# A hybrid residual block on one core: attention in steps of head pairs, triangle sums in fp32r, and half of the adaLN product in another stage

## The chip, the core and the metric

One core of a Trainium2 chip runs the whole block as one program. The metric is the time on the device in microseconds, median of the runs. Engines: TensorE (PE, with its weight loads PEld), VectorE (DVE), ScalarE (ACT), GpSimd (POOL), and SyncE (SP), which here issues most DMAs.

## What is computed

x is 1024 tokens by 1024 channels, fp32. The part that matters, cut from the reference:

```python
mod = cond @ w_ada[l] + b_ada[l]          # shift1, scale1, gate1, shift2, scale2, gate2
h = rms_norm(x, norm1_g[l]) * (1 + scale1) + shift1
proj = h @ w_in[l]
# stick-breaking attention, 8 heads of 64, for each query block and all keys up to it:
z = einsum('bhqd,bhkd->bhqk', q, k) * dh ** -0.5
strict = s_pos < t_pos
log_beta = log_sigmoid(z)
log_keep = where(strict, log_beta - z, 0.0)
after = cumsum(log_keep, axis=3, reverse=True) - log_keep
a = where(strict, exp(log_beta + after), 0.0)
o = einsum('bhqk,bhkd->bhqd', a, v)
# merge of the two branches, then output projection and the second norm
merged = sigmoid(g_sb) * (o_sb @ w_branch_sb[l]) + sigmoid(g_hg) * (o_hg @ w_branch_hg[l])
x = x + gate1 * (merged @ w_out[l])
h2 = rms_norm(x, norm2_g[l]) * (1 + scale2) + shift2
```

Behind that come a router over 64 experts, a shared expert and the routed experts, which take the second half of the time and which the change leaves alone.

## The kernel before

The program writes its TensorE work out as one list of jobs (line 261 on). Each job fills one PSUM bank of a ring of six and is emptied by the engine that `emptier` names; all engines walk the same list in order, and semaphores count jobs filled and emptied. The order of the list is the order of the work.

**Attention.** A step is (head pair hp, query half g of 512 tokens, key block j, head hh). There are 4 pairs, two query halves, key blocks from the diagonal down to 0 (4 for g = 0, 8 for g = 1), two heads: 96 steps. A step's tile is 128 keys by 512 - c0 queries, where c0 cuts off the queries before the key block: widths 128, 256, 384, 512 on the four diagonal blocks, then 512. For step m the list has a z job (keys times queries, contraction over 64 partitions, line 647), an s job (line 654) and an o job (values times weights, 64 output partitions, line 663), with z three steps ahead of s and o three steps behind it (LAG_S, LAG_O = 3, 3).
Between them: ScalarE makes log(1 + exp(-|z|)) in three passes (Abs, Exp, Ln, line 932); VectorE makes -log_keep (`a_nlk`, line 1337, masked on diagonal blocks, line 1341) and log_beta (`a_lb`, line 1343); TensorE sums -log_keep over the keys behind each key in the block, with the triangle `later` in fp32, and adds, with `ones`, the running sum of the blocks already passed, which GpSimd keeps in `run` (line 1549); VectorE subtracts the total from log_beta (line 1349); ScalarE takes the exponential into `a_p`; GpSimd masks it on diagonal blocks (line 1556).

**adaLN.** The first third of mod is needed at the start. The other four sixths (gate1, shift2, scale2, gate2: 4096 columns in eight blocks of 512) are made in the attention: after the subtraction of every s job VectorE does one slice of 8 per block, a sum over 8 slices of w_ada times a column of silu(c) (lines 1357 and 1360); then TensorE sums over the partitions with `ones` (job a2) and VectorE adds the bias (line 1365). Weights come as 2 MB per block, into region `a2_w`.

**Merge.** For each of 8 output columns dc and two halves of tokens four jobs: bs, bh (branch projections, 4 fp32 products each), gs, gh (gates, 24 fp32r products each, on high and low parts). The last column does its gates first. ScalarE makes the high parts of the gate weights and VectorE the low parts (line 1249) at the start of each column; ScalarE takes the sigmoid, VectorE multiplies (line 1371), GpSimd adds (line 1561). SyncE loads the weights of column dc + 2 when the last gate job of dc is filled, and behind the last of them `w_out` (line 492), x again, the router and the shared expert.

## Time and profile before

| what | before |
| --- | --- |
| median of 3 runs | 2763.67 us (2760.54 to 2765.81) |
| profiled execution, span | 2760.2 us |
| PE busy | 2623.7 us (95%) |
| DVE busy | 1632.1 us (59%) |
| ACT busy | 1077.0 us (39%) |
| POOL busy | 654.6 us (24%) |
| chain that ended last | PE 88%, DVE 4%, POOL 3%, issue 2% |

The span is that of one profiled execution; the runs that are timed lie within 6 us around it. A busy PE is not a PE at its peak: an fp32 product is two records (passes), an fp32r product one, and a record outlasts the slot that it takes. What an instruction costs an engine that is never idle is the distance from its start to the next start.

### The profile page before, as it was taken

How to read it: one execution, taken by the hardware profiler on the slowest of the kernel's cores; microseconds unless marked ns; L12 is line 12 of the kernel's file. 1: busy time of each engine (PE TensorE's matmuls, PEld its weight loads, DVE VectorE, ACT ScalarE, POOL GpSimd, SP SyncE). 2: the span in 40 equal slices, each digit the busy share in tenths (PEclk: the TensorE clock that was granted, in tenths of full speed). 3: DMA queues.
4: the chain of work that ended last, by engine and by line, in shares of the span. 5: the costliest groups of instructions: out<-in, count | busy, mean ns of one | idle time of the engine just before them, and what ended most of it. 6: DMA issues, size and time to landing. Idle time of an engine off the chain costs nothing.

```text
span 2760.2 us, 33115 instructions
## 1 busy us (share of the span) xinstructions
PE 2623.7 (95%) x9360; PEld 1610.4 (58%) x9360; DVE 1632.1 (59%) x2378; ACT 1077.0 (39%) x1616; POOL 654.6 (24%) x848
## 2 busy tenths in 40 slices
PE   4999999989999999899949999999999999999998
PEld 3445545533333666645416777777677777777775
DVE  6022244477775111123637778777777778777786
ACT  3012133256665111011005555554555555555553
POOL 0000000034442000011372333333333333333332
PEclk9998998889999999999979999999999999999999
DMA  7010010021111111221228988889889856756565
GB/s 276 8 31 15 16 31 23 0 92 61 62 61 54 46 46 46 91 104 46 68 95 264 277 235 219 228 249 314 263 248 275 217 140 165 229 119 153 138 159 150
DMA packets 241389, 366.92 MB, mean 133 GB/s; under 512 B 21104, under 2 KB 189040, under 8 KB 233648
## 3 DMA queue, kind: packets, MB, share of 16 engines
q1 hardware_dynamic: 202464, 265.63, 28.4%
q0 software_dynamic: 38864, 100.52, 17.9%
q8 instruction: 34, 0.56, 0.1%
q14 instruction: 27, 0.22, 0.0%
HBM read 539.94 MB, written 75.69 MB: 223 GB/s over the span
## 4 chain that ended last, share of the span: by engine, by line
PE 88%; DVE 4%; POOL 3%; issue 2%; ACT 1%; DMA 1%; SPq 0%; POOLq 0%; DVEq 0%; ACTq 0%
PE ps L565 82%; PE ps L755 4%; POOL slot_table L1579 3%; PE ps L772 1%; DVE tmp L1082 1%; DMA region<-in_w_ada 0%; ACT region L829 0%; DVE h_low L1244 0%; POOL tmp L1549 0%; PE ps L713 0%; DVE tmp L1042 0%; POOL region L1556 0%; DVE tmp L1041 0%; DVE region L1088 0%; DVE gate_parts L1249 0%
## 5 line engine op out<-in xcount | busy, mean ns | idle before, releaser
L565 PE MATMUL ps<-region 128*128 128x512 f32 (+8 forms) x3496 | 1418.2, 555 | 18.7 <-DVE region L1279 7.0
L565 PEld LDWEIGHTS ps<-region 128*128 128x128 f32 (+2 forms) x3496 | 603.0, 192 | 700.8 <-issue 630.7
L565 PE MATMUL ps<-gate_up_parts,rows_high 128*128 128x512 f32 x2032 | 680.4, 416 | 3.0 <-DVE rows_low L1443 3.0
L1452 DVE TENSOR_TENSOR gate_up_parts<-gate_up,gate_up_parts 128x1024 fp32r<-128x1024 f32 x512 | 591.5, 1218 | 3.4 <-ACT gate_up_parts L1006 3.3
L1006 ACT CAST gate_up_parts<-gate_up 128x1024 fp32r<-128x1024 f32 x512 | 498.8, 1056 | 59.4 <-DMA out_rows<-region 39.0
L829 ACT ACTIVATE region<-ps 128x256 f32<-128x256 f32 (+4 forms) x275 | 122.8, 448 | 911.8 <-PE ps L565 902.7
L565 PEld LDWEIGHTS ps<-gate_up_parts,rows_high 128*128 128x128 f32 x2032 | 382.7, 188 | 136.2 <-issue 59.8
L565 PE MATMUL ps<-gate_up_parts,rows_low 128*128 128x512 f32 x1016 | 399.1, 393 | 0.0
L1613 POOL DMA_INDIRECT out_rows<-region,tmp x127 | 225.9, 1778 | 384.7 <-DVE region L1436 306.0
L1436 DVE SCALAR_TENSOR_TENSOR region<-ps,tmp,region 128x512 f32<-128x512 f32 x254 | 190.7, 751 | 170.9 <-PE ps L565 170.9
L565 PEld LDWEIGHTS ps<-gate_up_parts,rows_low 128*128 128x128 f32 x1016 | 191.1, 188 | 41.6
L829 ACT ACTIVATE region<-region 128x512 f32<-128x512 f32 (+4 forms) x316 | 167.3, 545 | 62.7 <-DVE region L1349 32.3
L1443 DVE TENSOR_TENSOR rows_low<-ps,rows_high 128x512 fp32r<-128x512 f32 x256 | 165.0, 685 | 32.9 <-ACT rows_high L996 32.9
L565 PE MATMUL ps<-h_high,gate_parts 128*128 128x512 f32 x512 | 167.7, 404 | 10.7 <-DVE gate_parts L1249 10.7
L755 PE MATMUL ps<-ident,region 128*128 128x128 f32 x1024 | 136.4, 276 | 41.8 <-DMA region<-h_rows,tmp 41.8
L996 ACT CAST rows_high<-ps 128x512 fp32r<-128x512 f32 x256 | 137.6, 589 | 72.5 <-PE ps L755 72.4
L1371 DVE TENSOR_TENSOR tmp<-tmp,ps 128x512 f32<-128x512 f32 x32 | 22.0, 687 | 239.1 <-ACT tmp L829 203.6
L1599 POOL DMA_INDIRECT region<-h_rows,tmp x128 | 135.4, 1058 | 110.2 <-POOL tmp L1596 108.5
L1543 POOL COPY tmp<-region 128x128 f32<-128x128 f32 x64 | 19.8, 309 | 586.7 <-DVE region L1341 562.7
L755 PEld LDWEIGHTS ps<-ident,region 128*128 128x128 f32 x1024 | 126.4, 194 | 42.7 <-issue 42.6
L1596 POOL COPY tmp<-tmp 128x1 int32 (+1 forms) x128 | 24.4, 191 | 403.3 <-PE ps L755 403.3
L565 PEld LDWEIGHTS ps<-h_high,gate_parts 128*128 128x128 f32 x512 | 97.6, 191 | 34.9 <-issue 15.0
(212 smaller groups left out, 1756.9 us busy)
## 6 DMA issues: line engine op xcount, KB each, us to landing
gate_up<-in_w_e_gate SPq DMA_DIRECT2D x128, 1024.0 KB
gate_up<-in_w_e_up SPq DMA_DIRECT2D x128, 1024.0 KB
region<-in_w_e_down SPq DMA_DIRECT2D x127, 1024.0 KB
region<-in_w_ada SPq DMA_DIRECT2D x12, 2048.0 KB, 9.3
region<-in_w_in SPq DMA_DIRECT2D x36, 512.0 KB, 4.2
region<-in_x SPq DMA_DIRECT2D x16, 512.0 KB, 14.9
out_rows<-region SPq DMA_DIRECT2D x9, 512.0 KB, 2.6
region<-in_w_in SPq DMA_DIRECT2D x2, 2048.0 KB, 22.5
```

The lines of the kernel that those rows point to most:

```text
L565: return pe.matmul(o, l, r, start=start, stop=stop, skip_group_check=skip)
L755: last = pe.transpose(ps[kh][:, P * q:P * q + P], xg[b][:, 4 * kh + q:D:KD], ident[:, :])
L772: last = pe.transpose(ps[4][:, P * k:P * k + P], e_a[b][:, k:FE:2], ident[:, :])
L829: return act.activation(out_, in_, func, **kw)
L996: act.copy(xg_hi[b][:, 4 * kh:4 * kh + 4, :], ps[kh][:, :].rearrange("p (k t) -> p k t", k=4)).then_inc(xt_hi, 1)
L1006: act.copy(gu_hi[b][:, 2 * q:2 * q + 2, :], e_gu[b][:, 2 * q:2 * q + 2, :]).then_inc(w_hi, 1)
L1436: dve.scalar_tensor_tensor(e_y[b][:, sl], ps[5 + half][:, :], gate, gate2b[:, sl], ALU.mult, ALU.mult).then_inc(y_sb, 1)
L1443: dve.tensor_tensor(xg_lo[b][:, 4 * kh:4 * kh + 4, :], ps[kh][:, :].rearrange("p (k t) -> p k t", k=4), xg_hi[b][:, 4 * kh:4 * kh + 4, :]. ...
L1452: dve.tensor_tensor(gu_lo[b][:, ks, :], e_gu[b][:, ks, :], gu_hi[b][:, ks, :].bitcast(F32), ALU.subtract).then_inc(w_lo, 1)
L1579: pool.indirect_dma_start(out=tab_d, out_offset=bass.IndirectOffsetOnAxis(ap=rowi[:, s:s + 1], axis=0), in_=pay[:, s, :], in_offset=None). ...
L1599: pool.indirect_dma_start(out=xg[b], out_offset=None, in_=h2_d, in_offset=bass.IndirectOffsetOnAxis(ap=gat_idx[b].bitcast(U32), axis=0), b ...
L1613: pool.indirect_dma_start(out=out, out_offset=bass.IndirectOffsetOnAxis(ap=sca_idx[b].bitcast(U32), axis=0), in_=e_y[b], in_offset=None, c ...
```

## The change

Attention in steps of head pairs (48 in place of 96). z and o jobs hold one product for each of the two heads; z goes into two banks of a pair (banks 0 and 1 or 2 and 3, by turns), s into banks 4 and 5. Elementwise work takes both heads in one instruction of up to 1024 elements, over two PSUM banks. -log_keep is split into a high part (GpSimd, a cast to fp32r) and a low part (VectorE), and the triangle is multiplied with both in fp32r. The total over passed blocks stays in PSUM over a turn: before the triangle of block m the rest of block m-1 (`upto_r` = ones - later) is added, so the bank then holds the sum of all later keys. The running sum on GpSimd goes. The diagonal mask is no longer a product after the exponential: VectorE adds -1e9 (`unseen`) to log_beta. o lags by one step, s comes ahead of z in each round.
The adaLN slices leave the attention: VectorE does one after each of the 64 merge jobs, from a ring of two slices of 256 KB that SyncE loads between the weights of the columns; the a2 jobs stand in the middle of the next column, and the last one behind the merge.

The diff, cut:

```diff
-LAG_S, LAG_O = 3, 3
+LAG_S, LAG_O = 3, 1
+        n_hi = [part(2 * BANK * r, 2, BANK, of=keep_high) for r in range(3)]
+        a_nlk = [part(A_HG + 3072 + 2 * BANK * r, 2, BANK) for r in range(3)]
+        n_lo = [part(2 * BANK * r, 2, BANK, of=keep_low) for r in range(3)]
+        a_lb = [part(A_HG + 6144 + 2 * BANK * r, 2, BANK) for r in range(4)]
-        a2_w = part(A_W, KD, BANK)
+        a2_w = [part(A_HG + 7168 + BANK * r, BANK) for r in range(2)]
...
         for m in range(-LAG_S, NS + LAG_O):
+            if 0 <= m < NS:
+                job("s", m)
             if m + LAG_S < NS:
                 job("z", m + LAG_S)
-            if 0 <= m < NS:
-                job("s", m)
-                if m % A2_STEPS == KD + 1:
-                    job("a2", m // A2_STEPS)
             if m >= LAG_O and m - LAG_O < NS:
                 job("o", m - LAG_O)
...
-            for kind, half in order:
+            for i, (kind, half) in enumerate(order):
                 job("mg", kind, dc, half)
+                if i == 3 and dc:
+                    job("a2", dc - 1)
+        job("a2", KD - 1)
...
+            def load_ada_slices(b):
+                for k in range(KD):
+                    u = KD * b + k
+                    if u >= 2:
+                        sp.wait_ge(a2_slice, u - 1)
+                    c0 = 2 * D + BANK * b
+                    sp.dma_start(a2_w[u % 2], ada_v[:, k, c0:c0 + BANK]).then_inc(a2_in[u % 2], 16)
...
-            sp.wait_ge(a2_slice, 8 * KD)
+            wait_filled(sp, "pj", *chunks[-1], 1)
             load_merge(0)
...
             load_merge(1)
-            for dc in range(2, KD):
-                wait_filled(sp, "mg", "gh", dc - 2, 1)
-                load_merge(dc)
+            sp.dma_start(part(A_HG + 8192, 4 * D), b_ada[0:1, 2 * D:6 * D].to_broadcast([P, 4 * D])
+                         ).then_inc(bada_in, 16)
+            for dc in range(KD):
+                load_ada_slices(dc)
+                if dc + 2 < KD:
+                    wait_filled(sp, "mg", "gh", dc, 1)
+                    load_merge(dc + 2)
 
             wait_filled(sp, "mg", "gh", KD - 1, 1)
...
                 elif kind == "s":
                     m = j[1]
-                    hp, g, jb, hh, q, c0, diag = steps[m]
-                    pe.wait_ge(nlk_ready, m + 1)
-                    last = mm(pb[:, c0:BANK], later[:, :], a_nlk[m % 4][:, c0:BANK], True, True)
+                    hp, g, jb, q, c0, diag = steps[m]
                     if q:
-                        r0 = c0 + P if diag else 0
-                        pe.wait_ge(run_ready, m - 1)
-                        last = mm(pb[:, r0:BANK], ones[:, :], run[hh][q % 2][:, r0:BANK], False, True, True)
+                        r0, r = steps[m - 1][4], (m - 1) % 3
+                        for hh in range(2):
+                            for n_ in (n_hi, n_lo):
+                                mm(ps[4 + hh][:, r0:BANK], upto_r, n_[r][:, hh, r0:BANK], False, False, True)
+                    pe.wait_ge(nlo_ready, m + 1)
+                    for hh in range(2):
+                        mm(ps[4 + hh][:, c0:BANK], later_r, n_hi[m % 3][:, hh, c0:BANK], q == 0, False, True)
+                        last = mm(ps[4 + hh][:, c0:BANK], later_r, n_lo[m % 3][:, hh, c0:BANK], False, True, True)
...
+            def stick_weights(m):
+                p = a_lb[m % 4][:, :, steps[m][4]:BANK]
+                act.wait_ge(s_read, m + 1)
+                A(p, p, ACT.Exp).then_inc(p_ready, 1)
...
                 elif kind == "z":
                     m = j[1]
-                    c0 = steps[m][5]
-                    e = a_e[m % 2][:, c0:BANK]
+                    c0 = steps[m][4]
+                    e, z = a_e[m % 2][:, :, c0:BANK], ps_pair[m % 2][:, :, c0:BANK]
                     act.wait_ge(filled, n + 1)
...
                     if m >= 2:
-                        act.wait_ge(dve_evac, v_count[where["z", m - 2] + 1])
-                    step(A(e, pb[:, c0:BANK], ACT.Abs))
+                        act.wait_ge(z_read, m - 1)
+                    step(A(e, z, ACT.Abs))
                     step(A(e, e, ACT.Exp, scale=-1.0))
                     A(e, e, ACT.Ln, bias=1.0).then_inc(l_ready, 1)
+                    if m >= LAG_S:
+                        stick_weights(m - LAG_S)
...
+            def keep_and_beta(m):
...
+                dve.wait_ge(l_ready, m + 1)
+                if m >= 3:
+                    wait_filled(dve, "s", m - 2)
+                if m >= 4:
+                    wait_filled(dve, "o", m - 4)
+                ins = dve.scalar_tensor_tensor(nlk, z, 0.0, e, ALU.max, ALU.add)
+                if diag:
+                    step(ins)
+                    d = a_nlk[m % 3][:, :, c0:c0 + P]
+                    ins = V(d, d, bc(before[:, :].unsqueeze(1), [P, 2, P]), ALU.mult)
+                ins.then_inc(nlk_ready, 1)
+                dve.scalar_tensor_tensor(lb, z, 0.0, e, ALU.min, ALU.subtract).then_inc(z_read, 1)
+                if diag:
+                    dve.wait_ge(z_read, m + 1)
+                    d = a_lb[m % 4][:, :, c0:c0 + P]
+                    step(V(d, d, bc(unseen.unsqueeze(1), [P, 2, P]), ALU.add))
+
+            def keep_low_part(m):
+
+                nlk, hi, lo = (a[m % 3][:, :, steps[m][4]:BANK] for a in (a_nlk, n_hi, n_lo))
+                dve.wait_ge(nhi_ready, m + 1)
+                V(lo, nlk, hi.bitcast(F32), ALU.subtract).then_inc(nlo_ready, 1)
...
+            def ada_slice_sum(u):
+                b, k = u // KD, u % KD
+                w, cs = a2_w[u % 2], sc_col[:, k:k + 1]
+                dve.wait_ge(a2_in[u % 2], 16 * (u // 2 + 1))
...
+                    dve.wait_ge(filled, n + 1)
+                    dve.wait_ge(z_read, m + 1)
+                    V(lb, lb, ps_pair[2][:, :, c0:BANK], ALU.subtract).then_inc(s_read, 1)
+                    if m + 1 < NS:
+                        keep_low_part(m + 1)
+                    if m + 2 < NS:
+                        keep_and_beta(m + 2)
...
-                elif kind == "out":
+                if kind == "mg":
+                    ada_slice_sum(merge_jobs.index(n))
+                if kind == "out":
...
+            def split_keep(m):
+
+                c0 = steps[m][4]
+                nlk, hi = (a[m % 3][:, :, c0:BANK] for a in (a_nlk, n_hi))
+                pool.wait_ge(nlk_ready, m + 1)
+                pool.tensor_copy(hi, nlk).then_inc(nhi_ready, 1)
```

## Rows read from the trace of the kernel before

**Rows 1.** Page: busy share and granted clock of TensorE in forty slices.

```profile
PE   4999999989999999899949999999999999999998
PEclk9998998889999999999979999999999999999999
```

**Rows 2.** Stretches: length; busy us and count of PE, PEld, DVE, ACT, POOL; clock.

```profile
659.03:733.43 74.40, 73.34 (x190) 27.08 (x189) 55.64 (x107) 48.26 (x99) 30.75 (x53) 1.00 0.16 57
733.43:807.84 74.41, 73.34 (x190) 27.07 (x189) 55.65 (x107) 48.25 (x99) 30.73 (x53) 1.00 0.16 57
883.70:1127.10 243.40, 243.39 (x880) 166.59 (x880) 39.43 (x39) 27.40 (x39) 16.45 (x13) 0.99 0.15 39
1127.10:1171.90 44.80, 37.37 (x129) 25.22 (x129) 6.90 (x7) 4.87 (x7) 3.79 (x3) 0.96 0.34 130
```

**Rows 3.** Timeline of TensorE (start us, us, operation): a 512-column step of one head.

```profile
697.50 2.12 PE L565 MATMUL ps<-region 128*64 128x512 f32 x4
699.55 1.12 PE L565 MATMUL ps<-region,later 128*128 128x512 f32 x2
700.52 1.02 PE L565 MATMUL ps<-tmp,ones 128*128 128x512 f32 x2
701.47 2.13 PE L565 MATMUL ps<-region 128*64 128x512 f32 x4
```

**Rows 4.** Timeline of TensorE: dense fp32 passes, then fp32r products in the merge.

```profile
404.64 7.03 PE L565 MATMUL ps<-region 128*128 128x512 f32 x16
...
903.39 0.62 PE L565 MATMUL ps<-h_high,gate_parts 128*128 128x512 f32 x2
904.08 0.62 PE L565 MATMUL ps<-h_high,gate_parts 128*128 128x512 f32 x2
```

**Rows 5.** Timeline of VectorE: 512-column operations back to back.

```profile
692.00 0.68 DVE L1343 SCALAR_TENSOR_TENSOR region<-ps,region 128x512 f32<-128x512 f32 x1
692.59 0.68 DVE L1349 TENSOR_TENSOR region<-region,ps 128x512 f32<-128x512 f32 x1
```

**Rows 6.** Timeline of GpSimd and ScalarE: 128-element copy, 1024-element cast.

```profile
661.04 0.29 POOL L1543 COPY tmp<-region 128x128 f32<-128x128 f32 x1
...
878.49 1.04 ACT L871 CAST gate_parts<-region 128x1024 fp32r<-128x1024 f32 x1
```

**Rows 7.** Groups by form, attention (count, busy us, mean ns): ScalarE, GpSimd, VectorE.

```profile
L829 ACT ACTIVATE region<-region 128x256 f32<-128x256 f32 x48 | 19.8, 413 | 6.1 <-DVE region L1349 3.6 <-PE ps L565 1.5
L1549 POOL TENSOR_TENSOR tmp<-tmp,region 128x512 f32<-128x512 f32 x32 | 40.7, 1271 | 46.5 <-PE ps L565 44.9 <-issue 1.6
L1360 DVE SCALAR_TENSOR_TENSOR region<-region,sc_col 128x512 f32<-128x512 f32 x56 | 43.4, 775 | 0.0
```

**Rows 8.** Timeline at the last two columns of the merge: VectorE, GpSimd, TensorE.

```profile
1127.84 0.69 DVE L1371 TENSOR_TENSOR tmp<-tmp,ps 128x512 f32<-128x512 f32 x1 [4.40 <-ACT tmp L829]
1128.70 3.51 DVE L1249 TENSOR_TENSOR gate_parts<-region,gate_parts 128x1024 fp32r<-128x1024 f32 x2 [0.18 <-ACT gate_parts L871]
...
1128.61 1.26 POOL L1561 TENSOR_TENSOR region<-tmp 128x512 f32<-128x512 f32 x1 [16.50 <-DVE tmp L1371]
...
1132.36 0.73 PE L565 MATMUL ps<-h_high,gate_parts 128*128 128x512 f32 x1 [5.25 <-DVE gate_parts L1249]
```

**Rows 9.** Timeline after the merge: output weights issued, output projection starts.

```profile
1156.02 0.37 SPq L492 DMA_DIRECT2D region<-in_w_out  x1
...
1171.93 41.44 PE L565 MATMUL ps<-region 128*128 128x512 f32 x96 [2.21 <-POOL region L1561]
```

**Rows 10.** DMA issues (count, KB each, median us from issue to landing).

```profile
region<-in_w_out SPq DMA_DIRECT2D x1, 4096.0 KB, 12.7
h_rows<-region SPq DMA_DIRECT2D x8, 512.0 KB, 2.6
region<-in_w_branch_sb SPq DMA_DIRECT2D x8, 256.0 KB, 5.7
```

**Rows 11.** Timeline of TensorE: 64-column products, neighbours in opposite quarters.

```profile
412.45 3.20 PE L565 MATMUL ps<-region 64*128 64x64 f32 x18
```

More of the change, by code:

```diff
@@ L179, in build_program @@
         sq_t = [part(A_O + 3584, BANK), sqx[:, :]]
-        run = [[tmp[:, (2 * hh + b) * BANK:(2 * hh + b + 1) * BANK] for b in range(2)] for hh in range(2)]
+        a_e = [tmp[:, 2 * BANK * r:2 * BANK * (r + 1)].rearrange("p (h n) -> p h n", h=2) for r in range(2)]
+        a2_sum = sqx[:, :]
         padtab = sqx[:, 0:2 * P].rearrange("p (i c) -> p i c", c=2)
@@ L206, in build_program @@
         zrow = part(A_HG + 10240, D)
-        ps = [ctx.enter_context(nc.psum_tensor(f"ps{b}", [P, BANK], F32)) for b in range(8)]
+        banks = ctx.enter_context(nc.psum_tensor("ps", [P, 8 * BANK], F32))
+        ps = [banks[:, BANK * b:BANK * b + BANK] for b in range(8)]
+        ps_pair = [banks[:, 2 * BANK * b:2 * BANK * (b + 1)].rearrange("p (h n) -> p h n", h=2) for b in range(4)]
         h2_d = nc.dram_tensor("h2_rows", (T, D), F32, kind="Internal").ap()
@@ L397, in build_program @@
             v_count.append(v_count[-1] + (e == "V"))
-            slot_of.append(len(ring_jobs) if e else -1)
-            if e:
-                ring_jobs.append(n)
+            if j[0] == "z":
+                mine = [2 * (j[1] % 2), 2 * (j[1] % 2) + 1]
+            elif j[0] == "s":
+                mine = [4, 5]
+            elif e:
+                mine = [turn % RING]
+                turn += 1
+            else:
+                mine = []
+            bank_of.append(mine[0] if mine else None)
+            before_in_bank.append(sorted({newest[b] for b in mine if b in newest}))
+            for b in mine:
+                newest[b] = n
         guess_no, guesses = {}, 0
@@ L663, in _ @@
+                    pe.wait_ge(nlo_ready, m + 1)
+                    for hh in range(2):
+                        mm(ps[4 + hh][:, c0:BANK], later_r, n_hi[m % 3][:, hh, c0:BANK], q == 0, False, True)
+                        last = mm(ps[4 + hh][:, c0:BANK], later_r, n_lo[m % 3][:, hh, c0:BANK], False, True, True)
                 elif kind == "o":
                     m = j[1]
-                    hp, g, jb, hh, q, c0, diag = steps[m]
+                    hp, g, jb, q, c0, diag = steps[m]
                     turn = 2 * hp + g
-                    if q == 0 and hh == 0 and turn >= 2:
+                    if q == 0 and turn >= 2:
@@ L674, in _ @@
                         wait_emptied(pe, where["pt", "v", TT - 2])
-                    p0, h = DH * hh, 2 * hp + hh
-                    last = mm(ps[6 + turn % 2][p0:p0 + DH, c0:BANK], vtok[:, jb, DH * h:DH * h + DH],
-                              a_p[m % 4][:, c0:BANK], q == 0, jb == 0, True)
+                    for hh in range(2):
+                        p0, h = DH * hh, 2 * hp + hh
+                        last = mm(ps[6 + turn % 2][p0:p0 + DH, c0:BANK], vtok[:, jb, DH * h:DH * h + DH],
+                                  a_lb[m % 4][:, hh, c0:BANK], q == 0, jb == 0, True)
                 elif kind == "a2":
@@ L681, in _ @@
                     pe.wait_ge(a2_slice, KD * (b + 1))
-                    last = mm(pb[:, :], ones[:, :], a2_sum[b % 2], True, True)
+                    last = mm(pb[:, :], ones[:, :], a2_sum, True, True)
                 elif kind == "mg":
@@ L1132, in _ @@
             four = lambda ap: ap.rearrange("p t (i j) -> p t i j", j=NG)
+            def keep_and_beta(m):
+                hp, g, jb, q, c0, diag = steps[m]
+                e, nlk, lb = (a[:, :, c0:BANK] for a in (a_e[m % 2], a_nlk[m % 3], a_lb[m % 4]))
+                z = ps_pair[m % 2][:, :, c0:BANK]
+                if m == 0:
+                    step(dve.tensor_copy(later_r, later[:, :]))
+                    step(V(upto_r, ones[:, :], later[:, :], ALU.subtract))
+                    step(dve.tensor_scalar(unseen, before[:, :], -1.0, 1.0e9, ALU.add, ALU.mult))
+                dve.wait_ge(l_ready, m + 1)
[18 more added lines that the diff above has]
+                V(lo, nlk, hi.bitcast(F32), ALU.subtract).then_inc(nlo_ready, 1)
             def second_norm(t):
@@ L1253, in _ @@
                             step(ins)
-                if mine and kind != "z":
+                if mine:
                     dve.wait_ge(filled, n + 1)
@@ L1338, in _ @@
[L1338 to L1343 removed]
+                    if 1 <= j[1] < LAG_S:
+                        keep_and_beta(j[1] - 1)
+                    if j[1] == LAG_S - 1:
+                        keep_low_part(0)
```

147 lines of the change are left out of this document (45 added, 102 removed).

## The prediction, made before the changed kernel was run

> **What bounds the kernel now.** The page comes first: TensorE is busy in nearly every slice and its clock is at full speed almost throughout [rows 1], so what counts is TensorE's own time wherever it is dense. The cut by stages, made where the chain of waits repeats itself, shows the two stages that the change touches. One head pair of the attention takes 74.41 us, of which TensorE is busy 73.34, VectorE 55.65, ScalarE 48.25 and GpSimd 30.73; the merge from 883.70 on is TensorE without a gap, VectorE busy 39 of 243 us [rows 2]. The pair before it, from 659.03, has the same numbers to 0.01, so the period is 74.4 and four of them make the attention, about 298 us.
>
> **Price list from rows.** In the timeline one 512-column step of one head (o, z, triangle, ones: four fp32 products of two passes each) runs from 697.50 to 701.47, 3.97 us [rows 3]. Dense fp32 work shows 16 passes in 7.03 us; the record outlasts its slot by some 0.16, as 1.12 against 0.97 in rows 3, so a product of 512 columns is 0.86 [rows 4]. A product in the attention thus carries (3.97 - 4 x 0.86) / 4 = 0.13 on top. fp32r products in the merge come three in 0.69 (903.39 to 904.08), 0.23 each [rows 4].
>
> **TensorE per head pair, before.** 24 z, 24 triangle and 24 o products of 9216 columns each, 20 ones products of 7168 and 2 adaLN sums of 1024: 35840 columns are 70 full widths, 70 x 0.86 = 60.2, plus 94 x 0.13 = 12.2, together 72.4. Measured 74.41, so 2.0 are waits.
>
> **After.** z and o stay fp32: 48 products, 18432 columns, 36 x 0.86 + 48 x 0.13 = 37.2. Triangle and ones become fp32r on two parts: 12 steps x 4 with the triangle and 10 x 4 with its complement, 88 x 0.23 = 20.2, plus 22 group starts at about 0.1 = 2.2. Sum 59.6. Unseen in the trace: an fp32r product under 512 columns, of which there are 48 of the 88. If it goes by columns it is 0.06 to 0.17 and the pair loses another 5.5 us; at the fp32 rate (0.21, 0.43, 0.64 for 128, 256, 384 columns) it costs 0.2 more each, 9.7 us a pair. I take 0.23 for all, since the merge rows are the nearest.
>
> **Do the other engines keep up?** VectorE: 0.59 from start to start at 512 columns [rows 5], so about 1.12 at 1024; 48 operations over 36864 elements come to 42, sixteen 256-element masks to 5.5: 47.5. ScalarE: 0.41 for 256 elements [rows 7], 1.04 for 1024 [rows 6]; four passes over widths 256, 512, 768 (twice each) and 1024 (six times) are 4 x 10 = 40, plus copies 1.2. GpSimd makes the high part: 128 elements copy in 0.29 [rows 6], a two-input sum of 512 takes 1.27 [rows 7], so 1024 elements cost between 1.1 and 2.4; I take 1.2, for it is a copy. All are under 59.6. What is left is latency. In a full step TensorE does s(m) 2.0, z(m+3) 2.0, o(m-1) 2.0. VectorE, from s(m-1) filled, needs 1.2 for the subtraction, 1.1 for the low part and 2.3 for the next keep and beta: the z banks are free at +4.7, TensorE comes for them at +6; the low part is there at +2.4 and wanted at +4. The high part has 2.3 from the keep to VectorE's wish for it, so even 2.4 hides. ScalarE, with z filled at +2, has three passes and the stick weights done at +6.3; o(m-1) is due at +8. At narrow steps TensorE is quick (3.5 us) while VectorE works at the next wide diagonal steps with masks (4.5): walking it through a turn, z waits once, about 1 us per pair. The masks and their waits lie under TensorE elsewhere; without that cover they cost VectorE's 5.5. The pair: 60.6, that is 13.8 less, four pairs -55. The start (the low part waits for the second step's keep) and the tail (subtraction, exponential and o now handle two heads: 2 x 1.9 for 2 x 1) give back 2 + 2. **Attention -51**, the adaLN products' departure included.
>
> **The merge.** It takes four things.
> (a) The adaLN sums: 8 products, 0.95 each as in rows 3. Six lie in the dense stream: +5.7; the last two are in (c).
> (b) VectorE is in order. At a column's end (gate projection filled at 1127.1) it multiplies at 1127.84 and starts the next gate weights' low parts at 1128.70, which take 3.51 beside GpSimd's sum; TensorE needs them 2 x 4 x 0.86 = 6.9 after the fill, so 1.6 are to spare; only in the last column, where gates go first, it waits (5.25) [rows 8]. Now three adaLN slices of 0.775 [rows 7] stand between. Two are in SBUF; the third's DMA is issued only when the first is consumed, at about 1129.9 (the sum on GpSimd holds a two-input operation, rows 8). Landing: 2.6 for 512 KB to the row scratch, 5.7 for 256 KB queued behind 1 MB [rows 10]; I take 2.4, alone in its queue. Third slice over at 1133.2, low parts (2.5, GpSimd idle) at 1135.9, TensorE there at 1134.0. Wait 1.9 in six columns, 11, and 3.6 in the last: +15. With 5.7 it is 3.3 more seven times, +23. With neither contention nor latency below 2, about +8.
> (c) SyncE issues the output weights after the last slice. Before: issued at 1156.02 (gates filled), 12.7 to land, so 1168.7, hidden: the projection starts at 1171.93, released by GpSimd's last sum [rows 9, 10]. Call 1156.02 G. Now slice 63 may load only when slice 61 is used, which stands behind the second branch product: G + 0.95 (an adaLN product) + 6.9 + 0.7 + 0.8 = G + 9.4. Weights issued at G + 9.8, landed at G + 22.5 against a start at G + 15.9: +6.6. The last adaLN product hides in that wait, as does the x load behind it.
> (d) The stretch that holds the 5.25 us stand has a mean clock of 0.96 [rows 2], so some 3.6 us of its 44.8 at half rate, 1.8 lost. The stand at the projection will cost the same again: +1.8.
> SyncE's other loads cost nothing: the weights of column dc+2 now queue behind the slices of column dc and leave some 3 us later, wanted 35 us on; column 0's leave earlier; the moved b_ada load (2 MB) is wanted 20 us on. GpSimd loses its running sums and masks and gains one copy a step. **Merge +29.**
>
> **Sum.** -51 + 29 = -22. Profiled execution 2760.2 of span against the median of 2763.67; a span of 2738, and the same difference on the median gives 2742.
>
> **Rivals.**
> (1) *Neighbour tiles overlap.* z's two products are now adjacent and use opposite row halves of the array, o's opposite column halves. If they ran together, TensorE would save 2 x 18 x 0.43 = 15 us or more and VectorE bound a pair at 49: 11.5 less, 46 in all, giving 2696. Against it: 64-column products that alternate between opposite quarters take 3.20 for 18 passes, 0.18 a pass [rows 11], which is above the 0.05 of their columns; no two start together. The Trainium skill (TensorE: Matmul & The Clock Gate, Part 3: Packing small matmuls) says that matmuls in distinct row groups run concurrently. By that rule this rival would be the result; rows 11 don't show it for fp32. Chance 0.14.
> (2) *Narrow fp32r products run at the fp32 rate*: +39, giving 2781, slower. One mechanism, in the 48 narrow products; from 0.12 more each it eats the whole gain. For: nothing but the missing row; against: no row has the columns and the format coupled. 0.08.
> (3) *The clock falls in the narrow steps of each pair* (some 13 us at half rate): the page shows 8 for it in slices with 64-column products [rows 1]. +6.5 a pair, giving 2768. 0.07.
> (4) *Slices land late* (5.7): +23, giving 2765, no change. 0.11.
> (5) *A loop not hidden*, on VectorE or GpSimd, of 0.2 to 0.4 a step: +10 to +19, giving 2752 to 2761; faster still for the most part. 0.08.
> (6) *It doesn't do what it says*: the diff removes the fp32 products outright; none.
>
> **Chances.** Likeliest 0.52 (2728 to 2752). What this kernel's measurement tells from no change is 0.2%, 5.5 us. Faster: 0.52 + 0.14 + 0.05 = 0.71. Same: 0.11 + 0.02 = 0.13. Slower 0.16, from (2), (3) and a late landing with contention. The range reaches from near (1), part of an overlap, to (3): 2703 to 2768.
>
> **What would show it.** Right: TensorE over 95% busy in the attention, period near 60.6; about 0.23 per fp32r product at every width; VectorE near 48 a pair; in the merge a 1 to 3 us stand of TensorE before the gate products of columns 1 to 6, 8 to 9 at the last; output weights issued 9 to 10 us after the last gate product. Wrong: z or o records that start together and a period near 50 (1); 128- to 384-column fp32r spacing above 0.3 (2); clock below 1.0 in a pair (3); slices landing in over 4 us (4); z or o waits in wide steps on VectorE (5).

## The result and the profile after

The changed kernel takes **2703.48 us** (median; 2696.72 to 2705.57) against 2762.2 of the kernel before on the same chip: a ratio of 0.9782, 95% interval 0.9768 to 0.9797. That is 58.7 us less where 22 were forecast. The profiled execution is the quickest of the four, with a span of 2695.0 us, so spans give 65.2 us less; the other three took 2703 to 2706 us and have no trace.

Cut at the same three places as in the kernel before (first z product of the attention, first cast of the merge, first product of the output projection), the time went here:

| stretch | before | after | change | forecast |
| --- | --- | --- | --- | --- |
| attention | 303.2 | 210.2 | -93.0 | -51 |
| merge, to the start of the output projection | 301.0 | 328.8 | +27.8 | +29 |
| all else of the span | 2156.0 | 2155.9 | 0 | 0 |

The merge came out as forecast; the whole miss is in the attention. Stretches of the kernel before, columns as in [rows 2]:

```profile
567.70:870.91 303.21, 298.60 (x752) 110.97 (x752) 221.32 (x424) 193.14 (x392) 122.96 (x208) 0.97 0.16 56
870.91:1171.93 301.02, 287.87 (x1025) 194.82 (x1025) 57.86 (x56) 43.12 (x58) 20.24 (x16) 0.99 0.19 56
```

Stretches of the kernel after; the second is one head pair, which answers to the pairs of [rows 2]:

```profile
567.95:778.17 210.22, 166.36 (x736) 84.65 (x736) 197.39 (x258) 158.15 (x200) 39.73 (x48) 0.94 0.00 1
656.48:707.44 50.96, 42.16 (x188) 22.19 (x188) 49.19 (x65) 39.52 (x51) 9.93 (x12) 0.93 0.00 0
778.17:1107.02 328.85, 297.10 (x1041) 197.44 (x1041) 105.65 (x128) 43.12 (x58) 26.89 (x16) 0.97 0.36 107
```

A pair takes 51.0 us (the next one 50.7), not 60.6, and the engine without gaps is VectorE (49.2 busy), not TensorE (42). The timeline of VectorE shows one round of four operations, from 707.44 to 711.97, without a wait:

```profile
707.44 1.22 DVE L1187 TENSOR_TENSOR keep_low<-region,keep_high 128x1024 fp32r<-128x1024 f32 x1
708.58 1.22 DVE L1171 SCALAR_TENSOR_TENSOR region<-ps,tmp 128x1024 f32<-128x1024 f32 x1
709.71 1.21 DVE L1177 SCALAR_TENSOR_TENSOR region<-ps,tmp 128x1024 f32<-128x1024 f32 x1
710.84 1.21 DVE L1407 TENSOR_TENSOR region<-region,ps 128x1024 f32<-128x1024 f32 x1
711.97 1.22 DVE L1187 TENSOR_TENSOR keep_low<-region,keep_high 128x1024 fp32r<-128x1024 f32 x1
```

So a full step is 4.53 us, 1.13 an operation. The timeline of TensorE has first narrow products of both heads, then the same full step (a step of one head is in [rows 3]; "64x512 f32 x8" are the eight passes of two z and two o products):

```profile
678.57 0.27 PE L585 MATMUL ps<-keep_high,triangles 128*128 128x128 f32 x1
678.68 0.28 PE L585 MATMUL ps<-keep_low,triangles 128*128 128x128 f32 x1
...
678.96 0.28 PE L585 MATMUL ps<-keep_low,triangles 128*128 128x256 f32 x1
679.08 0.28 PE L585 MATMUL ps<-keep_high,triangles 128*128 128x256 f32 x1
...
682.41 0.34 PE L585 MATMUL ps<-keep_high,triangles 128*128 128x384 f32 x1
682.58 0.34 PE L585 MATMUL ps<-keep_low,triangles 128*128 128x384 f32 x1
...
710.98 2.14 PE L585 MATMUL ps<-region 64*128 64x512 f32 x8 [0.79 <-DVE region L1177]
713.05 0.50 PE L585 MATMUL ps<-keep_high,triangles 128*128 128x512 f32 x1
713.38 0.40 PE L585 MATMUL ps<-keep_low,triangles 128*128 128x512 f32 x1
713.62 0.39 PE L585 MATMUL ps<-keep_high,triangles 128*128 128x512 f32 x1
...
715.50 0.49 PE L585 MATMUL ps<-region 64*128 64x128 f32 x4 [0.35 <-DVE region L1177]
```

TensorE waits for VectorE before z. The eight passes are over in 2.07 us (710.98 to 713.05), where the prediction priced 4.0: by [rows 4] four products of 512 columns are 3.44 one behind the other. A line names the shape of its first pass only; here the o products behind the z products are 512 columns wide too. The fp32r products are 0.23 to 0.24 apart at 512 columns, as priced, but 0.11 and 0.12 at 128 and 256 and 0.17 at 384, where 0.23 was taken as well.

**In the merge**, the timeline of VectorE at the end of a middle column, then of TensorE there and in the last column (what [rows 8] show of the last two columns before):

```profile
822.44 0.69 DVE L1422 TENSOR_TENSOR tmp<-tmp,ps 128x512 f32<-128x512 f32 x1 [4.09 <-ACT tmp L852]
823.05 2.42 DVE L1297 SCALAR_TENSOR_TENSOR sqx<-region,sc_col,sqx 128x512 f32<-128x512 f32 x2
826.59 0.75 DVE L1297 SCALAR_TENSOR_TENSOR sqx<-region,sc_col,sqx 128x512 f32<-128x512 f32 x1 [1.12 <-DMA region<-in_w_ada]
827.26 2.47 DVE L1318 TENSOR_TENSOR gate_parts<-region,gate_parts 128x1024 fp32r<-128x1024 f32 x2
...
829.88 0.47 PE L585 MATMUL ps<-h_high,gate_parts 128*128 128x512 f32 x1 [1.31 <-DVE gate_parts L1318]
...
1057.98 0.77 PE L585 MATMUL ps<-h_high,gate_parts 128*128 128x512 f32 x1 [8.13 <-DVE gate_parts L1318]
1058.54 0.63 PE L585 MATMUL ps<-h_low,gate_parts 128*128 128x512 f32 x1
```

Three slices stand ahead of the low parts, the last waits for its DMA, and TensorE stands 1.31 us in a middle column and 8.13 in the last (5.25 before). The page has the landing of a slice at 2.7 us:

```profile
region<-in_w_ada SPq DMA_DIRECT2D x64, 256.0 KB, 2.7
```

The end of the merge in the chain of waits (start, us, what):

```profile
1087.56 3.00 DMA region<-in_w_ada
...
1092.77 14.16 DMA region<-in_w_out
```

The gates are filled at 1081.5. Only then does VectorE begin the eight slices of the last block (idle for 24.63 us before 1082.47), and the output weights are issued at 1092.77 and land as the projection starts, at 1107.02. In [rows 9] the issue was at 1156.02 and the start, at 1171.93, was GpSimd's.

### The profile page after: what moved, and what is told of

Its sections match the earlier page's. It is cut to its first block, busy times and chain, and to the rows that moved or that the text cites. A ratio compares the mean times of both kernels' runs of the same rounds, so it can differ in the third digit from the quotient of the medians.

```text
span 2695.0 us, 32216 instructions
## 1 busy us (share of the span) xinstructions
PE 2498.2 (93%) x9360; PEld 1585.0 (59%) x9360; DVE 1655.9 (61%) x2285; ACT 1044.0 (39%) x1424; POOL 577.2 (21%) x688
## 4 chain that ended last, share of the span: by engine, by line
PE 79%; DVE 10%; issue 3%; DMA 3%; POOL 3%; ACT 1%; SPq 0%; POOLq 0%; DVEq 0%; ACTq 0%
PE ps L585 73%; PE ps L778 4%; POOL slot_table L1619 3%; DVE keep_low L1187 1%; DVE region L1171 1%; DVE region L1177 1%; DMA region<-in_w_ada 1%; PE ps L795 1%; DVE tmp L1105 1%; DVE gate_parts L1318 1%; DMA gate_up<-in_w_e_up 1%; DMA region<-in_w_out 1%; DVE region L1175 0%; ACT tmp L852 0%; DVE region L1181 0%
## 5 line engine op out<-in xcount | busy, mean ns | idle before, releaser
L585 PE MATMUL ps<-region 128*128 128x512 f32 (+9 forms) x3496 | 1339.5, 556 | 62.8 <-DVE region L1177 32.2
L585 PEld LDWEIGHTS ps<-region 128*128 128x128 f32 (+2 forms) x3496 | 580.1, 192 | 692.0 <-issue 590.9
L852 ACT ACTIVATE region<-ps 128x256 f32<-128x256 f32 (+2 forms) x179 | 76.6, 429 | 833.3 <-PE ps L585 824.6
L1586 POOL CAST keep_high<-region 128x1024 fp32r<-128x1024 f32 (+3 forms) x48 | 39.7, 828 | 722.1 <-DVE region L1175 664.1
L852 ACT ACTIVATE tmp<-ps 128x512 f32<-128x512 f32 (+3 forms) x80 | 58.0, 725 | 307.9 <-PE ps L585 307.2
```

Source lines behind the costliest of these rows:

```text
L585: return pe.matmul(o, l, r, start=start, stop=stop, skip_group_check=skip)
L852: return act.activation(out_, in_, func, **kw)
L1586: pool.tensor_copy(hi, nlk).then_inc(nhi_ready, 1)
```

## The experiments

All are edits of the changed kernel and were timed against the kernel before in three to five rounds. **Theory O**: the products of the two heads, being neighbours on opposite halves of the array, run together, so TensorE falls below VectorE. **Rival S**: the passes go one behind the other, and TensorE is only cheaper than priced. **Rival C**: the gain is the fp32r format's. For each run, the row of its attention is shown (columns as in [rows 2]).

### Heads apart, three ways

z and o of a round are issued product by product. In the first run the order is z of head 0, o of head 0, z of head 1, o of head 1:

```diff
+            ORDER = "zozo"
...
+                    for i, c in enumerate(ORDER):
+                        if c == "o" and not seen["o"]:
+                            o_waits(m)
+                        last = z_head(n, seen[c]) if c == "z" else o_head(m, seen[c])
+                        seen[c] += 1
```

> The changed kernel with TensorE's order z of head 0, o of head 0, z of head 1, o of head 1 in each round, so that no two products that use opposite halves of the array stand next to each other. Theory A (neighbours in opposite halves run together, and that made TensorE cheap enough for VectorE to bound a pair): a full step costs TensorE about 1.9 + 4 x 1.0 = 5.9 us in place of 4.0, the pair goes from 50.8 to 58 to 60 us, the attention gains 30 to 38 us, total 2733 to 2741. Theory B (neighbours are only cheaper for lack of a wait and a drain between them, some 0.1 each): a full step is 4.4 at most, under VectorE's 4.53, the pair stays at 51, total 2703 to 2706.

The second has ORDER = "zooz" (o's products stay neighbours, z's don't), the third "ozzo" (z's do).

> The changed kernel with the order z of head 0, both o, z of head 1: the o products remain neighbours, the z products are parted. Theory A: TensorE's full step is 1.9 + 2 x 1.0 + 1.05 = 5.0 us, over VectorE's 4.53, so six full steps and a few others lose 0.4 each, and the second z comes later behind the wait for the stick weights: pair 53 to 55, total 2712 to 2720. Theory B: no change, 2703 to 2706.

> The changed kernel with the order o of head 0, both z, o of head 1: z remain neighbours, o are parted. Theory A: 5.0 us a full step as with z parted, pair 53 to 55, total 2712 to 2720; if only row halves overlap and column halves don't, parting o costs nothing (2703 to 2706) while parting z costs. Theory B: no change for either.

Measured: 2778.55 us, ratio 1.0046 (1.003 to 1.0062); 2788.57, 1.0088 (1.0071 to 1.0105); 2754.96, 0.9963 (0.9949 to 0.9977). Attention rows, in this order:

```profile
565.01:865.04 300.03, 275.10 (x736) 122.37 (x736) 198.99 (x258) 159.16 (x200) 39.65 (x48) 0.80 0.00 0
```

```profile
566.78:868.24 301.46, 270.01 (x736) 128.42 (x736) 199.31 (x258) 159.08 (x200) 39.63 (x48) 0.69 0.00 0
```

```profile
567.04:833.22 266.18, 206.83 (x736) 95.47 (x736) 198.60 (x258) 159.23 (x201) 39.63 (x48) 0.91 0.00 1
```

Forecast were 2733 to 2741, 2712 to 2720 and 2712 to 2720, so all three are slower than even the theory said. Taking the neighbours apart gives back all of the gain in the first two and 51 of 59 us in the third. The instructions are the same in number; TensorE's busy time goes from 166 to 275 and the granted clock falls from 0.94 to 0.80, 0.69 and 0.91. In a stretch of the first run where the clock is 1.00, TensorE is busy 27.3 of 30 us (690 to 720). So these orders do two things at once: they end the overlap, and they bring more waits and a lower clock. In the third, TensorE is busy 207 of 266 us, and its z stands behind o's wait for ScalarE. The granted clock has two levels, full and half, so a mean of 0.80 is 40% of the time at half rate, and it can account for at most 0.20 x 300 = 60 us of the first attention, 93 of the second and 24 of the third (an estimate from the rows above, as if TensorE alone set the time). Against 90, 91 and 56 us more than the changed kernel, that leaves at least 30 and 32 in the first and third that are not the clock's; in the second it may be all. The direction is O's, the size is not clean, and a cleaner edit was wanted.

### The same order on one half of the array

The first edit gives both z products the lower row half; the second also gives both o products of a step the same column half, so neither can overlap (in four of the 48 steps o keeps its halves). Number, order and size of all instructions stay; the results are not the reference's.

```diff
                     for hh in range(2):
-                        p0 = DH * hh
+                        p0 = 0
                         last = mm(ps[bank_of[n] + hh][:, c0:BANK], kT[p0:p0 + DH, hp, P * jb:P * jb + P],
```

> The changed kernel with both z products of a step on the lower row half (head 1 then takes head 0's q and k, so its attention is head 0's). Order, waits, widths and counts are those of the changed kernel; only the opposite halves are gone. Theory A (opposite row halves run together): from the first z to the o products 1.9 us in place of 1.05 at 512 columns, TensorE's full step 4.9 over VectorE's 4.53, total 2715 to 2740. Theory B (neighbours without a wait between them are cheap whatever their halves): no change, 2703 to 2706.

```diff
-                        p0, h = DH * hh, 2 * hp + hh
+                        p0, h = DH * (hh if turn % 2 == 0 and q == 3 else q % 2), 2 * hp + hh
```

> The changed kernel with both z products of a step on the lower row half and both o products on one column half (the half alternates from step to step; one step in twelve keeps its halves so that all of the sum's bank is written). Sums are then not the reference's. Order, waits and widths are those of the changed kernel. This is the array use that the forecast priced: full step 1.9 + 1.9 + 2.0 = 5.8 to 5.9 us, pair 58 to 60, attention 240 to 245 in place of 210, total 2733 to 2738 at full clock. If instead something other than the halves made the pair cheap, 2706 to 2712 as with z alone on one half.

Measured: 2706.11 us, ratio 0.9785 (0.9769 to 0.9802), and 2715.5, 0.9828 (0.9802 to 0.9853). Stretches and timeline of TensorE, z alone on one half:

```profile
568.31:784.25 215.94, 192.22 (x736) 99.27 (x736) 197.96 (x258) 158.71 (x200) 39.66 (x48) 0.96 0.00 1
```

```profile
715.63 2.99 PE L585 MATMUL ps<-region 64*128 64x512 f32 x8
718.55 0.50 PE L585 MATMUL ps<-keep_high,triangles 128*128 128x512 f32 x1
...
720.60 0.71 PE L585 MATMUL ps<-region 64*128 64x128 f32 x4
```

Both on one half:

```profile
566.33:797.84 231.51, 219.37 (x736) 112.10 (x736) 198.44 (x258) 159.00 (x201) 39.65 (x48) 0.95 0.00 1
```

```profile
722.34 3.84 PE L585 MATMUL ps<-region 64*128 64x512 f32 x8
...
726.11 0.50 PE L585 MATMUL ps<-keep_high,triangles 128*128 128x512 f32 x1
...
728.15 2.57 PE L585 MATMUL ps<-region 64*128 64x128 f32 x8
```

The same eight passes, all 512 columns wide, take 2.07 us on opposite halves, 2.92 with z on one half (715.63 to 718.55) and 3.77 with both (722.34 to 726.11): each pair that can't overlap costs 0.85 more, one product of 512 columns. 3.77 is the 3.44 of four serial products and 0.08 on top of each. In the changed kernel the two passes of opposite halves start 0.01 us apart (both at 710.98), on one half 0.43 or more. Four passes of 128 columns take 0.49 and 0.71. With both on one half TensorE is busy 219 of 231.5 us and bounds the full steps: from one group of z and o to the next it is 5.81 (722.34 to 728.15), where the prediction had 6.0 and VectorE needs 4.53.

That is theory O shown in the trace with the order, count and widths unchanged, and its price: 21.3 us of attention (231.5 to 210.2). The totals are below what was forecast for the two runs (2715 to 2740, and 2733 to 2738), and 2706 alone would even have spoken for the rival theory of the first. The trace says why: with z alone on one half a full step of TensorE is 4.97 (715.63 to 720.60), hardly more than VectorE's 4.53, so the attention grows by only 5.7 us (215.9 for 210.2); with both it grows by 21.3. Between the medians it is 12 us, because the profiled execution of the changed kernel is 6.8 us quicker than its median; two edits below that leave the attention alone have it at 210.7 and 210.8. Where those 7 us lie stays open, as the slower executions have no trace.

Rival S has its part too: with almost no overlap the attention takes 231.5, not the 252 of the forecast.

### Which engine bounds now

The low part of -log_keep moves from VectorE to GpSimd:

```diff
-                    if m + 1 < NS:
-                        keep_low_part(m + 1)
...
                 pool.tensor_copy(hi, nlk).then_inc(nhi_ready, 1)
+                pool.wait_ge(nhi_ready, m + 1)
+                pool.tensor_tensor(n_lo[m % 3][:, :, c0:BANK], nlk, hi.bitcast(F32), ALU.subtract).then_inc(nlo_ready, 1)
```

> The changed kernel with the low part made by GpSimd right behind the high part, in place of VectorE. It takes 1.13 of VectorE's 4.53 us in a full step. Theory A (VectorE alone bounds the attention): the next bound is ScalarE (4 x 1.05 = 4.2) or TensorE (4.0) in full steps; VectorE's sum falls from 49 to 39 a pair, and the pair to about 43, total 2703 - 31 = 2672. Rival C (the attention is bound by a loop of latencies and not by VectorE's own time): GpSimd's subtraction of 1024 elements takes about 2.2 us and lengthens the way from keep to triangle, so the pair stays at 51 or grows, total 2703 to 2725.

Measured: 2678.9 us, ratio 0.9702 (0.9682 to 0.9722). The attention loses 21.6 us, where 31 were expected:

```profile
566.48:755.12 188.64, 160.87 (x736) 82.11 (x736) 160.44 (x210) 156.59 (x200) 133.20 (x96) 0.96 0.00 1
```

GpSimd (start, us) in a full step, then ScalarE:

```profile
692.35 1.04 POOL L1582 CAST keep_high<-region 128x1024 fp32r<-128x1024 f32 x1 [0.39 <-DVE region L1171]
693.47 2.39 POOL L1584 TENSOR_TENSOR keep_low<-region,keep_high 128x1024 fp32r<-128x1024 f32 x1
```

```profile
694.20 1.04 ACT L852 ACTIVATE region<-region 128x1024 f32<-128x1024 f32 x1
...
698.39 1.04 ACT L852 ACTIVATE region<-region 128x1024 f32<-128x1024 f32 x1
```

VectorE was the bound: an operation of 1.13 less makes the full step 4.2 to 4.3 instead of 4.53. ScalarE, four passes without a gap, stops it there (4.19, 694.20 to 698.39), and so does TensorE, which in the same step goes from z to z without a gap in 4.26 (694.09 to 698.35); which of the two comes first was not told apart. GpSimd's 3.4 a step hide.

In the next run the triangle goes back to fp32, without a split; pairing, masks and totals stay:

```diff
-                        mm(ps[4 + hh][:, c0:BANK], later_r, n_hi[m % 3][:, hh, c0:BANK], q == 0, False, True)
-                        last = mm(ps[4 + hh][:, c0:BANK], later_r, n_lo[m % 3][:, hh, c0:BANK], False, True, True)
+                        last = mm(ps[4 + hh][:, c0:BANK], later[:, :], a_nlk[m % 3][:, hh, c0:BANK], q == 0, True, True)
```

> The changed kernel with the triangle and its complement in fp32 on the unsplit -log_keep; the high part on GpSimd and the low part on VectorE are gone. This is the step of head pairs with everything else of the change, but without fp32r. Theory A (neighbours overlap, so the pairing is the larger part of the gain): 44 fp32 products cost 32 x 0.86 + 44 x 0.13 = 33 us a pair, z and o together 20, sum 53.5 against 50.8; VectorE needs only 39. Total 2703 + 11 = 2714, more if the clock falls. Theory D (fp32r made the gain, the pairing little): z and o cost 37 a pair as in the kernel before, sum 70, total 2703 + 77 = 2780.

Measured: 2707.47 us, ratio 0.9797 (0.978 to 0.9813), which the changed kernel's interval overlaps.

```profile
568.30:786.49 218.19, 203.81 (x736) 84.67 (x736) 156.88 (x210) 157.50 (x200) 0.00 (x0) 0.98 0.00 1
```

```profile
714.03 4.05 PE L586 MATMUL ps<-region 64*128 64x512 f32 x12
...
719.73 3.42 PE L586 MATMUL ps<-region 64*128 64x128 f32 x12
```

Rival C falls: without fp32r 85 of the 93 us are still there. The split's 8 us of attention (218.2 to 210.2) are all that fp32r gives as long as VectorE makes the low part, since a full step of 5.70 on TensorE (714.03 to 719.73) is exchanged for one of 4.53 on VectorE, with the split's own operation in it. With the low part on GpSimd, the run before this one, it gives 29.6 (218.2 to 188.6).

### What moving the slices buys

The adaLN slices go back to the attention, the blocks loaded 2 MB at a time; the eight products and the bias are in neither stage:

```diff
                         keep_and_beta(m + 2)
+                    for u in range(4 * m // 3, 4 * (m + 1) // 3):
+                        ada_slice_sum(u)
...
-                if kind == "mg":
-                    ada_slice_sum(merge_jobs.index(n))
```

> The changed kernel with the 64 adaLN slices on VectorE in the attention again, four to three steps, with the 2 MB loads of the kernel before; the eight products with ones and the bias are left out (gate1, shift2, scale2 and gate2 are then the bias alone). Theory A (VectorE bounds the attention): 64 x 0.69 = 44 us more there, less up to 7 for its gaps at narrow steps; the merge loses its 28: total 2703 + 37 - 28 to 2703 + 44 - 28, 2712 to 2719. Rival C (a loop of latencies or TensorE bounds it): slices are hidden, total 2703 - 28 = 2675.

Measured: 2741.87 us, ratio 0.9919 (0.9902 to 0.9935).

```profile
568.18:850.20 282.02, 191.33 (x736) 96.34 (x736) 239.24 (x322) 159.96 (x201) 39.72 (x48) 0.82 0.15 53
```

The merge has its old time again (1890.2 us from the attention's end to the program's, 1889.3 before), and the attention costs 71.8 more, where 37 to 44 were expected. VectorE is busy 41.9 more of that; its gaps grow by 30 (42.8 for 12.8). The trace names them (the group by form: first slice of a block):

```profile
L1289 DVE TENSOR_SCALAR sqx<-region,sc_col 128x512 f32<-128x512 f32 x8 | 3.9, 486 | 33.1 <-DMA region<-in_w_ada 33.0
```

These 33.0 us are this run's own: it has one buffer for a block of 2 MB, makes the slices of all blocks without a pause, and VectorE waits for the next block seven times. The kernel before has one buffer too, but leaves four of twelve steps between the blocks. An estimate without these waits is 282.0 - 33.0 = 249: the slices then cost the attention 39 us, as a VectorE that bounds it should, and the rest of the change takes it from 303.2 to about 249. Against +27.8 in the merge the move is then worth some 5 to 11 us net (2741.9 - 33.0 - 2703.5 by medians, 38.8 - 27.8 by stages), not the 38 between the medians; the products that the run lacks would add to it. The granted clock of 0.82 is lower than in either stage of the kernel before (0.97, 0.99), and whether it adds something of its own stays open.

### The two waits in the merge

In the first run the slices of a column's last three jobs are made behind the low parts of the next gate weights (not in the last column):

```diff
+                    for u in kept:
+                        ada_slice_sum(u)
+                    kept.clear()
...
-                    ada_slice_sum(merge_jobs.index(n))
+                    u = merge_jobs.index(n)
+                    if u % KD >= 5 and j[2] < KD - 1:
+                        kept.append(u)
+                    else:
+                        ada_slice_sum(u)
```

> The changed kernel with one edit in the merge: VectorE makes the low parts of the next column's gate weights ahead of the three adaLN slices left at a column's end. If these slices are what TensorE waits for, the stand of 1.3 us goes in six columns and the last one falls from 8.1 to 5.2: -10.6, total 2693. If the load of the third slice or the high parts decide, no change: 2703. The price could be late slices further on, none expected before the product of the block.

In the second the last block's slices, their loads and their product move behind the output weights, into the output projection:

```diff
-        job("a2", KD - 1)
...
+                if t == 4:
+                    job("a2", KD - 1)
...
-                load_ada_slices(dc)
+                if dc < KD - 1:
+                    load_ada_slices(dc)
...
+            load_ada_slices(KD - 1)
```

> The changed kernel with the last block of adaLN moved into the output projection, slices and loads. If the slices queued ahead of the output weights on SyncE cause the stand before the projection (25.5 us from the last gate fill to its start), the projection starts 16 to 17 after the fill, -8.5 to -9.5, and one product of about 1 us moves behind it: total 2694 to 2696. If GpSimd's last sum or the x loads decide, less than 3.

Measured: 2688.3 us, ratio 0.9724 (0.9705 to 0.9742), and 2691.81, 0.9735 (0.9715 to 0.9755): 15 and 12 us less than the changed kernel by medians. In the traces the merge itself, up to the output projection, is 13.1 and 9.0 shorter (315.7 and 319.8 for 328.8). Chain of the first:

```profile
1040.57 2.26 DVE gate_parts L1319
...
1044.23 25.32 PE ps L585 x98
```

Chain of the second:

```profile
1090.95 1.26 POOL region L1606
```

In the first the chain goes from ScalarE's high part (1039.50) straight to the low parts, with no slice between; the last column's gates start at 1044.23 (1057.98 in the changed kernel, whose merge began 0.9 us later). In the second the output weights no longer count: the projection starts at 1099.23, released by GpSimd's last sum as in [rows 9]. Both waits were where the trace had them; in the merge the first is worth more than the 10.6 expected, the second the 8.5 to 9.5.

### All three together

Low part on GpSimd, low parts of the gate weights first, last block late: the three diffs above in one kernel.

> Three edits on the changed kernel: the low part on GpSimd (measured alone: 2679); in the merge the next column's low parts ahead of the three slices left at a column's end; the last block of adaLN (second half of gate2) in the output projection, its product behind the fifth row tile, its loads behind the shared expert's, so that the output weights leave when the gates are filled. Expected if the stands of TensorE in the merge are caused as the traces say: the six stands of 1.3 us and 2.8 of the last go, -10.6; the projection starts 16 after the gates and not 25.5, -9 with a product of 1 us to give back: total 2679 - 19 = 2660. Rival: something else is late at those points (the gate weights' high parts, the last sum of the merge), then 2670 or more.

Measured: **2659.61 us** (2659.29 to 2660.26), ratio 0.9622 (0.9606 to 0.9638), 44 us less than the changed kernel and the best of all. The attention takes 188.6 as with the first of the three edits alone; the row of the merge:

```profile
756.74:1065.09 308.35, 295.19 (x1039) 198.20 (x1039) 100.72 (x119) 43.12 (x58) 23.36 (x16) 0.98 0.37 111
```

The merge now takes 7.3 more than before the change (301.02), near the 6.0 of the seven products that it holds (0.85 each, below; the eighth is in the output projection), so the slices themselves hide.

## Why the prediction was right or wrong, point by point

**The step that failed is "z and o stay fp32: 48 products, 18432 columns, 36 x 0.86 + 48 x 0.13 = 37.2"**, and with it the sum of 59.6 that made TensorE the bound of a pair. It takes neighbours on opposite halves of the array as serial. They are not: eight passes take 2.07 us, and 3.77 once both kinds share a half. The outcome is that of rival (1), which had a VectorE-bound pair of 49 (50.8 measured) and 2696 us, at a chance of 0.14.

That rival was turned down by [rows 11], and this was an error of reading. Those rows hold no neighbours on opposite halves or quarters. By shape, the same stretch of TensorE (412.5 to 415.4) has two kinds of passes:

```profile
L565 PE MATMUL ps<-region 64*128 64x64 f32 x10 | 2.0, 291 | 0.0
L565 PE MATMUL ps<-region 128*128 128x64 f32 x8 | 1.7, 299 | 0.0
```

The code (job oh, line 630 on) takes the same row half for all 64-row products of one job, with a 128-row product behind each but the first. What the row prices is passes that share rows of the array. The trace before does have fp32 neighbours on opposite halves: job sc (line 612) writes 16 products of 64 output columns to the two column halves by turns:

```profile
189.58 1.15 PE L565 MATMUL ps<-region 128*64 128x64 f32 x32
```

These 32 passes are over in 1.08 us (the next starts at 190.66), 0.034 each, for the 0.17 of rows 11, and they start in twos 0.01 apart. So the overlap could be read before the change, at 64 columns and for column halves; that it holds at 512 columns and for row halves is what the runs add. The Trainium skill (TensorE: Matmul & The Clock Gate, Part 3: Packing small matmuls) says that matmuls in distinct row groups run concurrently. By that rule the trace agrees, here for fp32 in two passes: z's four passes take 1.06 us on opposite row halves (710.98 to 712.04) and 1.91 on one (715.63 to 717.54).

**A second term of the same sum was mis-sized: the narrow fp32r products, at 0.23 each.** They are 0.11 to 0.12 apart at 128 and 256 columns and 0.17 at 384, which by 16 products of each width is 4.6 us a pair. The 0.13 "on top" of each z and o product was a little too much: 3.77 for four is 0.94 each, 0.08 on top, which is 2.4 a pair. With almost no overlap TensorE is busy 219.4 us, 54.8 a pair for the 59.6 of the sum: 19 of the 21 us between 252 and 231.5. On paper the two terms are 7.0 a pair, and the four steps of o that keep their halves take off 3.4 us in all; the clock of 0.95 gives some back, which was not divided further. So of the 42 us missed in the attention some 21 are mis-sized terms and some 21 the overlap. Either would have moved the forecast the same way; VectorE's 49 a pair is where both end.

**The clock** was 0.94 in the attention (0.97 before), which rival (3) had the right way round, but TensorE is not the bound in the full steps; how much of it reached the time was not measured.

**Right in size:** VectorE 47.5 a pair (49.2; 1.13 an operation for 1.12); ScalarE 41 (39.5); GpSimd's cast 1.2 (1.04, hidden); wide fp32r products 0.23 (0.23 to 0.24). The departure of the adaLN slices is in the 47.5, but what it is worth was not said: some 39 of the attention's 93 us, by the estimate above.

**The merge, +29 forecast and +27.8 measured,** held by steps whose errors cancel. (a) The products: 0.85 each for 0.95 (from 1081.34 to the next work at 1082.19). (b) TensorE stands 1.3 in a middle column for 1.9, and 2.9 more in the last for 3.6; the landing is 2.7 for 2.4, and the slack 1.6 was read right. (c) is where it was short: output weights issued 11.2 behind the filled gates for 9.8, and the projection 25.5 behind them for 22.5 (15.9 before), as the 4 MB also took 14.2 to land for 12.7. What was missed: the block's sum is a single buffer, so the first slice of the last block waits for the product of the block before, which stands behind all four gate jobs. All eight slices, not three, come after the gates, each at the pace of its DMA (2.9 to 3.0 in the chain). (d) After the stand of 8.13 the products are 0.56 and 0.43 apart (1057.98, 1058.54, 1058.97) for 0.23, at a granted clock of 0.61 from 1058 to 1062; from 1107 to 1112, behind the stand at the projection, it is 0.50, the lower level of 1.2 GHz. So the clock takes its share at both stands. Six middle columns at 0.85 + 1.31, 2.9 in the last and 9.6 at the end are 25.4 of the 27.8; the other 2.4 were not divided; the clock's share is in them. Late landings, rival (4), did not come: 2.7, not 5.7.

**Rivals (2) and (5)** are out: no narrow fp32r product runs at the fp32 rate, and no loop of waits adds to VectorE's 4.53 a step.

## What to carry to other kernels

Before a row is used against a rival, look up in the code which half of the array each of its products uses, and have the row split by shape: a merged line names its first shape only. Then look for a row that does have the neighbours in question (here 16 small products had them), and give a rival that no row excludes the weight of an open question. When the first engine gets quicker, the gain ends at the second: cost its operations as carefully, and look for a third engine with room (here GpSimd took 2.4 us of work a step and VectorE's bound fell). Work moved into another stage should stand behind what that stage's bound waits for; put ahead of the gate weights' low parts it cost the merge 13 us, and ahead of the output weights another 9. A run that moves work back needs the old run's buffers and pauses too, or it measures its own waits: 33 us here.

## What the runs showed of the hardware that was not expected

- Two fp32 products of 64 rows (z) or 64 columns (o) on opposite halves: eight passes of 512 columns in 2.07 us, 2.92 with z on one half, 3.77 with both; four passes of 128 columns in 0.49 and 0.71. 32 passes of 64 columns, by turns on opposite column halves, take 1.08.
- The order of the same products on the same data decided both time and clock: z and o parted in three ways gave a granted clock of 0.80, 0.69 and 0.91 over the attention, against 0.94 with the heads side by side. Of their 56 to 91 us more, at least 30 are not the clock's in the first and third; in the second that stays open.
- fp32r products are 0.11 us apart at 128 columns, 0.12 at 256, 0.17 at 384 and 0.23 at 512.
- GpSimd subtracts two inputs of 1024 elements in 2.4 us beside a busy VectorE, and casts 1024 in 1.04.
